# Where the filler products of a head pair stand between the steps of two dependent recurrences

## The chip, the cores and the metric

The kernel runs on one core of one Trainium2 chip. The metric is the device time of one execution in microseconds. Three runs of the kernel before gave 1929.88, 1930.77 and 1931.48 us (median 1930.77).

## The reference, cut to what matters

One step of a decoder layer over 320 tokens (256 of a prompt, 8 sequences of 8 sampled tokens): an adaptive norm, a projection of 2048 to 4384 columns (`w_in`), a mixer of which half is causal pooling and half is RWKV-7 over 16 heads of 64, an output projection (`w_out`), a second norm and a top-2 mixture of 16 experts. The change concerns the RWKV part:

```
def step(S, inp):
    rt, wt, kt, vt, at, bt = inp
    sa = jnp.einsum('bhij,bhj->bhi', S, at)
    S = S * wt[:, :, None, :] + sa[..., None] * bt[:, :, None, :] + vt[..., None] * kt[:, :, None, :]
    return S, jnp.einsum('bhij,bhj->bhi', S, rt)
```

## The kernel before, in words

Everything is float32. The work stands in stages: `phase_a` (norm, first parts of the conditioning product), `phase_b` (projection, pooling and RWKV), `phase_mix` (output projection, router, experts). Each stage is a block in which every engine has a program of its own, written out by hand in order; semaphores hold the programs together.

In `phase_b` the 16 heads are worked on as 8 pairs; the two heads of a pair sit in the two halves of the 128 partitions. TensorE's program for one pair is the function `pair` (from line 757). Pair 0 and pair 7 are written out with constant semaphore values, pairs 1 to 6 are a loop on the engines, whose waits compare with registers. The 320 tokens are cut into 5 chunks of 64 (4 of the prompt, 1 that holds the samples). Within a chunk the recurrence is rewritten as a triangular system; its inverse is built by doubling, and only the 4 prompt chunks are then walked in order.

Two parts of `pair` are chains in which engines hand over to each other:

- The inverse levels (lines 823 to 839), `LEVELS` = 5 of them. In level n TensorE makes the product z of `abd` and `inv` (20 small matmuls), ScalarE copies it from PSUM to `zbd` in two copies (line 1017), TensorE makes the product e of `invt` and `zbd` and then its mirror image et (line 816 for all three), VectorE puts e into `inv` (line 1177, one instruction), and the next level's z needs that. From et VectorE updates `invt` (two instructions), which the next level's e needs. Level 5 has no e. I call the gap between z and e the z-gap, the place behind et the e-gap.
- The scan (lines 859 to 894), 4 steps. A step adds the state's part to two sums (lines 865 and 869), ScalarE copies one out (line 1024), TensorE makes u (line 875), VectorE and ScalarE copy a half of it each to `uv` (lines 1226 and 1026), TensorE makes the new state (line 885) and an output product (line 890), VectorE stores the state (line 1232), and the next step begins. I call the places before u, behind u and behind line 890 the G-gap, the U-gap and the ST-gap. In step 3 a larger product (line 880) also stands behind u.

Into these gaps, and others, the program puts filler: products that no chain of this pair waits for. For pairs 0 to 6 they are the projection columns of the next pair (`project`, line 691), for pair 7 the first part of the output projection (`mixed`, line 704). A pair has 48 of them (45 in pair 7), and one filler product is two products of 128x64 by 128x320, one for each half of the array; each shows as two MATMUL records, so a filler product is 4 records. `fill(n)` takes the next n from the list; the order of the list never changes. How many go in each gap is written by hand in the constants of line 408, in the order of the gaps: F_Z for the z-gap, F_E for the e-gap, F_G, F_U and F_ST for the scan.

Of the kernel before, what the change touches and what calls it, by code (L numbers as in the profile page):

```python
# [404 lines left out]

F_PREP, F_VT, F_TOK, F_Z, F_E, F_G, F_U, F_ST, F_Y, F_SCAN, F_END = 8, 2, 3, 2, 1, 1, 1, 1, 1, 4, 2
N_DVE, N_POOL = 42, 8
NPRE = 11  # L410
LEVELS = 5
# [1605 lines left out]
```

## Time and profile before

| | |
|---|---|
| median of 3 runs | 1930.77 us |
| profiled execution, its own time | 1937.04 us |
| its span | 1935.5 us |
| TensorE busy | 1789.1 us, 92% of the span |
| head pairs (from 291 to 758 us) | 467 us of the span |
| stage with the experts (from 1020 us) | 915.5 us |

Times in the rows are microseconds from the start of the span unless a duration is marked ns. TensorE has two rows of records: PEld, the load of the stationary operand, and PE, the products. A merged row gives the start of its first instruction, the time to the end of its last one, and how many there are. A product's duration includes its way through the array, so that neighbouring records overlap: how long the array is held by something is read from the distance between starts, not from the durations. "128*64" is the part of the array in use.

### The profile page before, as it was taken

To read this page: it belongs to the slowest core of one execution; us is meant where nothing else is said; L and a number is where in the kernel's file an instruction comes from. 1 tells how busy PE (TensorE), PEld (TensorE's weight loads), DVE (VectorE), ACT (ScalarE), POOL (GpSimd) and SP (SyncE) were. 2 spreads that over 40 slices of the span, in tenths; PEclk is the share of its full clock that TensorE was granted. 3 is DMA by queue.
4 is the path that set the end of the run, shared out by engine and by line. 5 is a ranking of instruction groups with operands and counts; after the bars stand their busy time and mean duration, and the time that the engine had idled before them with its cause. 6 is when DMAs were issued, how large, how long until landed. Compare 5 with 4: busy or idle time off the path is not lost.

```text
span 1935.5 us, 28983 instructions
## 1 busy us (share of the span) xinstructions
PE 1789.1 (92%) x11605; PEld 920.7 (48%) x11605; DVE 538.0 (28%) x1245; ACT 334.2 (17%) x715; POOL 322.5 (17%) x474
## 2 busy tenths in 40 slices
PE   4659999999999998898698999999999999999996
PEld 1217656555565555575343353443534435354352
DVE  2134225565545653112310211211111120211203
ACT  2001122233323332002301011010111000111012
POOL 0021011122202222000000220403113040130403
PEclk9669999999999999899699999999999999999998
DMA  9795365667656671853089999999999999999992
GB/s 299 257 339 169 74 182 169 214 192 244 189 162 215 202 224 45 240 177 127 1 336 428 428 427 428 428 428 429 422 428 429 428 428 427 428 428 429 428 426 107
DMA packets 191111, 573.93 MB, mean 297 GB/s; under 512 B 10691, under 2 KB 114461, under 8 KB 165363
## 3 DMA queue, kind: packets, MB, share of 16 engines
q1 hardware_dynamic: 187230, 563.76, 75.9%
q0 software_dynamic: 3200, 6.20, 1.1%
q10 hardware_dynamic: 631, 3.27, 0.6%
q8 instruction: 35, 0.57, 0.1%
q14 instruction: 15, 0.12, 0.0%
HBM read 567.78 MB, written 5.65 MB: 296 GB/s over the span
## 4 chain that ended last, share of the span: by engine, by line
PE 38%; DMA 6%; issue 4%; POOL 1%; ACT 1%; DVE 0%; POOLq 0%; SPq 0%; DVEq 0%
PE PS L1776 17%; PE PS L1809 10%; DMA ring<-in_w_up 6%; PE PS L1744 5%; PE PS L1763 4%; PE PS L1753 1%; POOL x L1983 1%; PE PS L1799 1%; ACT xs L1833 0%; ACT xs L1832 0%; POOLq L1695 0%; POOL pw L1969 0%; SPq L1329 0%; DVE x L1943 0%; DVE xt L1891 0%
## 5 line engine op out<-in xcount | busy, mean ns | idle before, releaser
L1776 PE MATMUL PS<-ring,xt 128*64 128x512 f32 x2048 | 493.3, 605 | 26.5 <-DMA ring<-in_w_up 25.1
L1776 PEld LDWEIGHTS PS<-ring,xt 128*64 128x64 f32 x2048 | 194.7, 138 | 291.4 <-issue 247.7
L1983 POOL TENSOR_TENSOR x<-x,tmp 128x512 f32<-128x512 f32 (+1 forms) x96 | 125.2, 1308 | 668.9 <-DVE tmp L1900 668.9
L1809 PE MATMUL PS<-ring,att 128*64 128x512 f32 x1024 | 227.5, 593 | 0.0
L691 PE MATMUL PS<-ring 128*64 128x320 f32 x1344 | 217.8, 437 | 0.0
L1809 PEld LDWEIGHTS PS<-ring,att 128*64 128x64 f32 x1024 | 116.8, 137 | 95.6 <-issue 58.3
L1900 DVE TENSOR_TENSOR tmp<-PS,catT 128x512 f32<-128x512 f32 (+1 forms) x96 | 66.1, 689 | 299.8 <-PE PS L1763 296.2
L364 PE MATMUL PS<-ring,silT 128*32 128x512 f32 x768 | 110.8, 703 | 39.4 <-DMA ring<-in_w_ada 36.4
L1911 DVE TENSOR_TENSOR sgt<-sgt,PS 64x1024 f32<-64x1024 f32 x16 | 19.4, 1213 | 425.9 <-ACT sgt L1839 425.9
L1428 PE MATMUL PS<-catT,ring 128*128 128x320 f32 x416 | 115.6, 440 | 8.6 <-DMA ring<-in_w_out 8.6
L1744 PE MATMUL PS<-h,pick 128*64 128x512 f32 x408 | 108.5, 606 | 10.0 <-DVE pick L1881 10.0
L1763 PE MATMUL PS<-ysb,pwt 128*128 128x512 f32 (+1 forms) x192 | 105.5, 636 | 5.4 <-DVE tmp L1900 2.8
L691 PEld LDWEIGHTS PS<-ring 128*64 128x64 f32 x1344 | 81.7, 137 | 59.1 <-issue 24.5
L1839 ACT ACTIVATE sgt<-PS 64x1024 f32<-64x1024 f32 x16 | 16.3, 1017 | 540.1 <-PE PS L1776 540.1
L724 PE MATMUL PS<-ring 128*128 128x320 f32 (+1 forms) x352 | 99.1, 441 | 6.4 <-DVEq L394 6.4
L1969 POOL TENSOR_SCALAR pw<-slotw,d,w 128x64 f32<-128x64 f32 x96 | 55.4, 593 | 281.2 <-issue 177.5
L1428 PEld LDWEIGHTS PS<-catT,ring 128*128 128x128 f32 x416 | 80.2, 194 | 42.8 <-issue 11.3
L724 PEld LDWEIGHTS PS<-ring 128*128 128x128 f32 (+1 forms) x352 | 64.7, 186 | 39.1 <-issue 11.5
L1744 PEld LDWEIGHTS PS<-h,pick 128*64 128x64 f32 x408 | 40.9, 139 | 74.0 <-issue 63.9
L1850 ACT COPY ysb<-PS 64x1024 f32<-64x1024 f32 x32 | 32.2, 1007 | 212.8 <-PE PS L1809 212.6
L364 PEld LDWEIGHTS PS<-ring,silT 128*32 128x32 f32 x768 | 22.3, 120 | 97.4 <-issue 65.9
L1763 PEld LDWEIGHTS PS<-ysb,pwt 128*128 128x128 f32 (+1 forms) x192 | 28.2, 173 | 77.1 <-issue 66.2
(418 smaller groups left out, 1714.5 us busy)
## 6 DMA issues: line engine op xcount, KB each, us to landing
ring<-in_w_gate SPq DMA_DIRECT2D x64, 2048.0 KB, 12.5
ring<-in_w_up SPq DMA_DIRECT2D x64, 2048.0 KB, 16.3
ring<-in_w_down SPq DMA_DIRECT2D x64, 2048.0 KB, 15.7
ring<-in_w_ada SPq DMA_DIRECT2D x48, 2048.0 KB, 8.2
ring<-in_w_in SPq DMA_DIRECT2D x34, 1024.0 KB, 7.3
ring<-in_w_out SPq DMA_DIRECT2D x16, 1024.0 KB, 7.6
x_a<-in_x_prompt ACTq DMA_DIRECT2D x2, 1024.0 KB, 8.5
sraw<-in_state_wkv POOLq DMA_DIRECT2D x8, 256.0 KB, 7.7
```

Of the source, the lines that this page charges most:

```text
L364: m = nc.tensor.matmul(psum[32 * g:32 * g + 32, :], silT[:, kt, :], abuf[:, u, k, :], start=(kt < 4), stop=(kt >= KT - 4))
L691: m = nc.tensor.matmul(PS[r, j, 0:T], wbuf[:, j, k, r], hT[:, k, :], start=(k == 0), stop=(k == KT - 1), skip_group_check=True)
L724: m = nc.tensor.matmul(PS[0:n, q % 4, 0:T], wbuf[:, q % 3, k, 0:n], hT[:, k, :], start=(k == 0), stop=(k == KT - 1))
L1428: m = nc.tensor.matmul(PS[:, j, 0:T], wo[:, j, k, :], catT[:, k, :], start=(k == 0), stop=(k == KT - 1))
L1744: m = nc.tensor.matmul(PS[C * (c % 2):C * (c % 2) + C, 4 + c // 2, :], pick[:, i, :], h2[:, i, 512 * c:512 * c + 512], start=(i == 0), sto ...
L1763: nc.tensor.matmul(PS[0:n_, 2 + r % 2, :], pwt[:, t0:t0 + n_], ysb[:, c, :], start=True, stop=True).then_inc(t_sc, 1)
L1776: m = nc.tensor.matmul(PS[C * g:C * g + C, c, :], xt[:, 4 * q + k, :], unit(2 * q + g, FE)[:, k, 512 * c:512 * c + 512], start=(q == 0 and ...
L1809: m = nc.tensor.matmul(PS[C * (c % 2):C * (c % 2) + C, 4 + c // 2, :], att[:, 2 * q + k, :], unit(u, D)[:, k, 512 * c:512 * c + 512], star ...
L1850: m = nc.scalar.copy(ysb[side[h], c::2, :], PS[side[c], 4:6, :])
L1900: nc.vector.tensor_tensor(tmp[0:n_, r % 2, :], PS[0:n_, 2 + r % 2, :], gtm[0:n_, i // 2, 512 * c:512 * c + 512], ALU.mult).then_inc(sc_ev, 1)
L1969: m = nc.gpsimd.tensor_scalar(pw[:, k, i, :], slotw[:, :], d01[:, k, i:i + 1], w01[:, k, i:i + 1], ALU.is_equal, ALU.mult)
L1983: nc.gpsimd.tensor_tensor(xx, xx, tmp[0:n_, r % 2, :], ALU.add).then_inc(x_ok, 1)
```

## The change

Four constants of one line. A level's three filler products all stand in its z-gap, and none is left behind et; in a scan step two stand in the G-gap, none in the U-gap, and one stays in the ST-gap (steps 0 to 2). The sums per level and per step are the same, so every other gap gets the same filler products as before.

```diff
-F_PREP, F_VT, F_TOK, F_Z, F_E, F_G, F_U, F_ST, F_Y, F_SCAN, F_END = 8, 2, 3, 2, 1, 1, 1, 1, 1, 4, 2
+F_PREP, F_VT, F_TOK, F_Z, F_E, F_G, F_U, F_ST, F_Y, F_SCAN, F_END = 8, 2, 3, 3, 0, 2, 0, 1, 1, 4, 2
```

## Rows read from the trace of the kernel before

**Rows 1.** The page, busy time by engine.
```profile
PE 1789.1 (92%) x11605; PEld 920.7 (48%) x11605; DVE 538.0 (28%) x1245; ACT 334.2 (17%) x715; POOL 322.5 (17%) x474
```

**Rows 2.** Windows by stage: engines' busy time, granted TensorE clock, DMA share, GB/s.
```profile
291.00:757.98 466.98, 466.61 (x5895) 268.54 (x5895) 256.56 (x593) 147.09 (x380) 89.99 (x137) 1.00 0.59 187
757.98:1020.00 262.02, 226.51 (x961) 137.84 (x959) 50.50 (x171) 43.01 (x94) 18.98 (x37) 0.90 0.52 177
1020.00:1935.50 915.50, 870.85 (x3763) 391.15 (x3762) 148.91 (x263) 104.32 (x150) 187.03 (x208) 0.98 0.97 411
```

**Rows 3.** Groups by line: filler products of pairs 0 to 6.
```profile
L691 PE MATMUL PS<-ring 128*64 128x320 f32 x1344 | 217.8, 437 | 0.0
```

**Rows 4.** Timeline of pair 1: first z, level 2 whole, end of levels.
```profile
356.07 0.80 PE L816 MATMUL PS<-inv,abd 128*64 128x64 f32 x20
...
359.74 0.78 PE L816 MATMUL PS<-inv,abd 128*64 128x64 f32 x20
...
360.32 1.28 PE L691 MATMUL PS<-ring 128*64 128x320 f32 x8
360.56 0.85 ACT L1017 COPY zbd<-PS 64x320 f32<-64x320 f32 x2 [2.79 <-PE PS L816]
...
361.54 0.80 PE L816 MATMUL PS<-zbd,invt 128*64 128x64 f32 x20
...
362.17 0.76 PE L816 MATMUL PS<-invt,zbd 128*64 128x64 f32 x20
362.50 0.52 DVE L1177 COPY_PREDICATED inv<-lvl_n,PS 128x320 f32<-128x320 int32 x1 [1.16 <-PE PS L816]
...
362.75 0.72 PE L691 MATMUL PS<-ring 128*64 128x320 f32 x4
363.07 0.84 PEld L816 LDWEIGHTS PS<-inv,abd 128*64 128x64 f32 x20 [0.17 <-DVE inv L1177]
...
363.29 0.76 PE L816 MATMUL PS<-inv,abd 128*64 128x64 f32 x20
...
373.29 1.06 PE L844 MATMUL PS<-ra,s0t 128*64 128x16 f32 x32
```

**Rows 5.** Timeline of pair 0 (written out): first z, end of levels.
```profile
295.66 0.80 PE L816 MATMUL PS<-inv,abd 128*64 128x64 f32 x20
...
312.41 1.06 PE L844 MATMUL PS<-ra,s0t 128*64 128x16 f32 x32
```

**Rows 6.** Timeline of pair 1: the scan, steps 0, 2 and 3.
```profile
377.00 0.76 PE L691 MATMUL PS<-ring 128*64 128x320 f32 x4
...
381.87 0.71 PE L691 MATMUL PS<-ring 128*64 128x320 f32 x4
381.97 0.21 ACT L1024 COPY ring<-PS 128x64 f32<-128x64 f32 x1 [0.68 <-PE PS L865]
...
382.41 0.29 PE L875 MATMUL PS<-ring,invt 128*64 128x64 f32 x4
...
382.53 0.71 PE L691 MATMUL PS<-ring 128*64 128x320 f32 x4
...
382.81 0.22 DVE L1226 COPY uv<-PS 64x64 f32<-64x64 f32 x1 [1.04 <-PE PS L875]
...
383.09 0.34 PE L885 MATMUL PS<-uv,late 128*64 128x64 f32 x4
...
385.64 0.76 PE L691 MATMUL PS<-ring 128*64 128x320 f32 x4
...
386.23 0.28 PE L885 MATMUL PS<-uv,late 128*64 128x64 f32 x4
```

**Rows 7.** Windows: end of pair 7 and of the stage; columns of rows 2.
```profile
750.00:765.00 15.00, 12.00 (x82) 6.00 (x81) 5.99 (x14) 4.19 (x8) 3.15 (x5) 1.00 0.11 20
765.00:775.00 10.00, 6.64 (x31) 3.67 (x32) 0.00 (x0) 2.75 (x2) 5.78 (x12) 0.66 0.64 214
```

## What the change does to the time: the prediction

> **What bounds the kernel now.** The page first: TensorE is busy 92% of the span [rows 1]. The windows by stage say where that matters. In the head pairs, 467 us long, TensorE's records cover 466.6 us at a granted clock of 1.00, while DMA is at 0.59; in the expert stage DMA is at 0.97 and 411 GB/s [rows 2]. So the pairs are TensorE's, the last stage is DMA's. The change touches the pairs alone. What follows them starts after them: TensorE ends its pairs, then the block ends, and the expert weights are only asked for behind that. What the pairs gain or lose should arrive at the end one to one.
>
> A busy share of 99.9% would say that the order inside a pair can't matter. It does not say that, because a product's record includes its way through the array and covers short pauses. Starts tell more. One filler product holds the array for 0.54 us: behind the last filler product of a level the next product starts at 363.29, and the filler started at 362.75 [rows 4]; in the scan it is 381.87 to 382.41, again 0.54 [rows 6]. (The group's busy time over its 336 products, 217.8 / 336 = 0.65 us, is more, since each stretch has the way through the array at its end [rows 3].) The 20 small matmuls of z, e or et hold it for 0.58 us when they follow something without a pause (359.74 to 360.32, 362.17 to 362.75) and 0.63 us when they start on an idle array (361.54 to 362.17) [rows 4]. One level so holds it for about 3 x 0.58 + 3 x 0.54 = 3.36 us, and its period is 363.29 - 359.74 = 3.55 us. Only 0.2 us of a level is idle. The gaps are almost full as they are, and what a different deal costs can be read gap by gap.
>
> **Part 1, the z-gap gets a third product.** The chain through the gap: z starts at 359.74, ScalarE copies from 360.56 for 0.85 us to 361.41, e starts at 361.54 [rows 4]. That is 1.80 us from z to e. TensorE's own work in it is 0.58 + 2 x 0.54 = 1.66 us, so two filler products fit. Three make 0.58 + 3 x 0.54 = 2.20 us, and 2.25 us where z starts on an idle array, which it will (part 2). TensorE takes its instructions in order, so e waits for the third product however early the copy is done: e comes 2.25 us after z. What is late next is TensorE itself; ScalarE's copy has 0.5 us to spare.
>
> **Part 2, nothing behind et.** Now the filler starts at 362.75 and holds the array to 363.29. VectorE's instruction on `inv` runs from 362.50 to 363.02, z's first weights are loaded at 363.07, and its products start at 363.29 [rows 4]: here the filler makes z late by 0.22 us. Without it z starts at about 363.07. The path from e to z is then the way to VectorE, its 0.52 us and 0.05 us to the load. The way is 362.50 - 361.54 = 0.96 us for an e that starts on an idle array; behind filler, e is 0.05 faster (part 1 makes it so), 0.91. Together 1.48, I take 1.49. TensorE has 1.16 us of work in that time, and the rest is idle.
>
> The new period is 2.25 + 1.49 = 3.74 us. From the first z to the product behind the levels (line 844) it is 4 periods, the last z-gap, and et alone: 4 x 3.74 + 2.25 + 0.58 = 17.79 us. Before it is 373.29 - 356.07 = 17.22 us in pair 1 [rows 4] and 312.41 - 295.66 = 16.75 us in pair 0 [rows 5]. The written-out pairs have cheaper waits behind the copy; since filler will hide the waits in both, the new figure holds for both. Levels: +0.57 us in each of 6 looped pairs, +1.04 us in each of 2 written-out ones (pair 7's filler has the same shape).
>
> **Part 3, the G-gap gets a second product.** In step 2 ScalarE's copy ends at 381.97 + 0.21 = 382.18, and u starts at 382.41, when the one filler product from 381.87 leaves the array [rows 6]. The gap is full already. The second product puts u at 382.95: +0.54 us. Step 0's filler at 377.00 stands behind a piece of the conditioning product and nothing it waits for is late, so it is +0.54 there too. Four steps, +2.16 us.
>
> **Part 4, nothing in the U-gap.** From u at 382.41, VectorE's copy runs 382.81 to 383.03 and the state's product starts at 383.09; the filler from 382.53 would have left the array at 383.07 [rows 6]. The copy binds as late as the filler does, so in steps 0 to 2 taking the filler away gives nothing: u to state stays 0.68 us, of which some 0.5 are now idle. In step 3 the product of line 880 stands in the gap and the copy is covered by it; the filler there runs 385.64 to 386.23 [rows 6] and is pure work, so its going gives 0.54 us back. The scan costs 2.16 - 0.54 = +1.62 us in each pair.
>
> **Does anything later in the pair take it up?** Only if TensorE now waits behind the scan for something that does not move with it. The records of the pairs without a pause, 99.9% of them, speak for none [rows 2]. ScalarE and VectorE work off the same semaphores and move along; loads run at 0.59 of the DMA engines with a shorter need per us than before. I cost all of this at nothing. Its bounds: TensorE's uncovered time in the pairs is 466.98 - 466.61 = 0.4 us in all, so at most that comes back; if the conditioning loads were late instead it would show as new waits at line 364.
>
> **Sum.** 6 x (0.57 + 1.62) + 2 x (1.04 + 1.62) = 13.1 + 5.3 = 18.5 us (from the unrounded terms). The profiled execution would go from 1937.04 to 1955.5 us, its span from 1935.5 to about 1954. The median before lies 6.3 us below the profiled execution; the sum is of differences within the pairs and goes on top of it: 1930.8 + 18.5 = 1949.3 us, +1.0%.
>
> The one term not shown by a row is how e starts behind three products and two waits. From below, the waits cost nothing: in step 3 the two waits behind the filler were met long before, and the next product starts 0.59 us after the filler, 0.54 and the 0.05 of an idle start [rows 6]. From above, they cost what shows behind the copy today, 361.54 - 361.41 = 0.13 us [rows 4], in 5 levels of 6 looped pairs: +3.9 us, 1953.2. I take nothing, by the nearer row.
>
> **Rivals.**
>
> A. The waits behind the filler are not hidden: 1953.2 us, as just worked out. For it: the loop's waits do cost something today (17.22 against 16.75 us). Against it: step 3.
>
> B. The levels cost nothing. If z starts 0.22 us earlier and the third product overlaps the copy's end better than the starts say, the two even out, and the scan alone remains: 8 x 1.62 = 13.0 us, 1943.8 us. Against it: 2.20 us of work don't go into 1.80.
>
> C. Faster. The place is the gap between z and e: if TensorE's filler held the array for less than its starts say, so that a product put in there were free, each level would keep its 1.80 us there and gain 0.22 us in 4 e-gaps and 0.54 us behind the last et; with the scan's G-gap free too, its last step gains 0.54. That is 0.88 + 0.54 + 0.54 = 1.96 us a pair, 15.7 in all, 1915.1 us. It decides at whether the chain through the z-gap is longer than TensorE's own work: it would have to be 2.20 us and is 1.80. ScalarE's copies would have to take 1.25 us in place of 0.85. The trace is against it in every level and both kinds of gap.
>
> D. The clock. In the pairs it is 1.00, and still 1.00 in a window with TensorE busy 12.00 of 15 us; it is 0.66 only in one with 6.64 of 10 [rows 7]. The change adds pauses of about 0.5 us, well inside the first. If they cost the pairs a mean of 0.90 as in the stage behind them [rows 2], that would be 467 x (1 / 0.90 - 1) = 52 us, 2001 us. The Trainium skill, page "TensorE: Matmul & The Clock Gate", section "Loop structure matters more than you think", speaks for this one: whether products stay at full speed is set by how densely the loop issues them. No row here shows a pause of this length cost anything; by that rule alone the time would be rival D's, by the rows it is the forecast's.
>
> That the change does not do what it says can be left aside: the filler list is the same and only taken from at other places.
>
> **Chances.** Forecast 0.84, A 0.05, B 0.07, C 0.02, D 0.02. The range reaches from just below B to A's end: 1943.5 to 1953.2. What a measurement of this kernel can tell from no change is 0.2%, 3.9 us. All but C, and a bare mix of C and B, are slower by more: slower 0.96, same 0.02, faster 0.02.
>
> **What would show it.** In the changed kernel's timeline: a period of the levels near 3.74 us in all pairs, with e exactly where the third filler product leaves the array and a pause of some 0.3 us before z; 12 records of filler in a row in each level; in the scan 8 in a row, u 1.08 us after the first of them, and u to state still 0.68 us with a pause. From the first z of pair 0 to that of pair 1 it is 63.1 us in place of 356.07 - 295.66 = 60.4 [rows 4, 5]. The stages behind it unchanged in length. It would be wrong if e came less than 2.1 us after z, if the period of the looped levels did not grow, or if the clock in the pairs fell below 1.00.

## The result

The changed kernel takes 1951.12 us in the median against 1931.12 us for the kernel before, run beside it: ratio 1.0101, 95% interval 1.0082 to 1.0121, that is +15.8 to +23.4 us. One of the changed kernel's four executions took 6457.22 us, at a granted clock of 0.32; it counts in the median 1951.12 but not in the ratio, and the other three (1949.62, 1950.26, 1951.99) have a median of 1950.26 us. The prediction was 1949.3 us, +18.5. The changed kernel's profiled execution took 1950.26 us, with a span of 1948.7.

The page first, busy time by engine, against [rows 1].

```profile
PE 1793.5 (92%) x11605; PEld 935.5 (48%) x11605; DVE 538.0 (28%) x1245; ACT 334.7 (17%) x715; POOL 323.0 (17%) x474
```

The page hardly shows the change: TensorE is still busy 92% of the span and 4.4 us more in all, though 18 us were lost in the pairs. The windows say more, with the columns of [rows 2]: first the pairs, from the first z to the end, then the stage with the experts.

```profile
291.91:773.70 481.79, 466.62 (x5858) 276.77 (x5854) 254.75 (x589) 148.37 (x382) 90.17 (x137) 1.00 0.57 180
...
1033.00:1948.70 915.70, 871.86 (x3758) 392.39 (x3754) 148.92 (x263) 103.48 (x150) 187.33 (x208) 0.98 0.97 410
```

The window of the pairs in [rows 2] begins 4.7 us ahead of the first z. From its first z to the end of its pairs, the kernel before reads:

```profile
295.66:759.50 463.84, 462.68 (x5858) 266.42 (x5854) 254.90 (x590) 148.28 (x382) 89.99 (x137) 1.00 0.59 187
```

TensorE's records left 463.84 - 462.68 = 1.2 us of it uncovered; now 481.79 - 466.62 = 15.2 us are uncovered, at a granted clock that is still 1.00. That is 14.0 of the 18.0 us lost. The other 3.9 are in the busy time itself (466.62 against 462.68 for the same products): a record outlasts the time in which its product holds the array, so it covers the first part of the pause behind it, and the pauses are longer than the uncovered time says. The stage with the experts has kept its length: from the first product of line 1776 to the end it is 1935.5 - 968.1 = 967.4 us before and the same, 1948.7 - 981.3 = 967.4 us, now. (The windows of 915.5 and 915.7 us say little by themselves, since their starts, 1020 and 1033 us, were chosen by hand.)

How long are the pairs? Two views of single lines tell it, by the first and last start (us) that they print: z's first start opens the stage and the first transpose of line 933 closes it. The kernel before:

```profile
L816 PE MATMUL PS<-inv,abd x800: 219/222/270, 295.7 to 735.8; 128*64 128x64 f32 x160
...
L933 PE MATMUL PS<-ident,zlast x27: 192/272/277, 759.6 to 764.6; 128*9 128x128 f32 x26, 32*9 32x32 f32 x1
```

The changed kernel:

```profile
L816 PE MATMUL PS<-inv,abd x800: 222/222/270, 291.9 to 748.5; 128*64 128x64 f32 x160
...
L933 PE MATMUL PS<-ident,zlast x27: 218/273/421, 773.8 to 779.1; 128*9 128x128 f32 x26, 32*9 32x32 f32 x1
```

759.6 - 295.7 = 463.9 us before, 773.8 - 291.9 = 481.9 us after: +18.0 us. I call this distance the pair stage. What stands ahead of it took 3.8 us less in this execution and what stands behind it 1.0 us less (1175.9 and 1174.9 us), neither of which the change touches; so the spans differ by only 13.2 us. The outer stages scatter: over the ten traces kept here the first z starts anywhere from 288.0 to 301.0 us. Each kernel has only one trace, so its pair stage is measured once, but its parts repeat: in this kernel the levels take 17.73 or 17.74 us in each of the 8 pairs and the scan 11.72 us, and parts that an experiment leaves alone come out within 0.01 us in another trace. That is why the pair stage is the better yardstick below.

Now the timeline of pair 1, the first z, level 2 whole and the end of the levels, against [rows 4]:

```profile
354.92 0.80 PE L816 MATMUL PS<-inv,abd 128*64 128x64 f32 x20
...
358.65 0.80 PE L816 MATMUL PS<-inv,abd 128*64 128x64 f32 x20
...
359.28 1.79 PE L691 MATMUL PS<-ring 128*64 128x320 f32 x12
359.50 0.85 ACT L1017 COPY zbd<-PS 64x320 f32<-64x320 f32 x2 [2.88 <-PE PS L816]
...
360.90 0.75 PE L816 MATMUL PS<-zbd,invt 128*64 128x64 f32 x20
...
361.48 0.75 PE L816 MATMUL PS<-invt,zbd 128*64 128x64 f32 x20
361.81 0.51 DVE L1177 COPY_PREDICATED inv<-lvl_n,PS 128x320 f32<-128x320 int32 x1 [1.36 <-PE PS L816]
362.37 0.66 PEld L816 LDWEIGHTS PS<-inv,abd 128*64 128x64 f32 x20 [0.28 <-DVE inv L1177]
...
372.65 1.06 PE L844 MATMUL PS<-ra,s0t 128*64 128x16 f32 x32
```

Read from starts: the three filler products hold the array from 359.28 to 360.90, 1.62 us, while ScalarE's copy has been done since 360.35. z to e is 2.25 us in place of 1.80. VectorE is done at 362.32, z's weights load at once, and in front of them the array is idle for 0.31 us: et's hold ends at 361.48 + 0.58 = 362.06. e to z is 1.47 us in place of 1.75. The period is 3.72 us and the levels take 372.65 - 354.92 = 17.73 us in place of 17.22. Pair 0, written out, has the same 17.73 us where it had 16.75 [rows 5]:

```profile
291.91 0.80 PE L816 MATMUL PS<-inv,abd 128*64 128x64 f32 x20
...
309.64 1.06 PE L844 MATMUL PS<-ra,s0t 128*64 128x16 f32 x32
```

The scan of pair 1, steps 0, 2 and 3, and the first product behind it, against [rows 6]:

```profile
376.36 1.30 PE L691 MATMUL PS<-ring 128*64 128x320 f32 x8
...
382.31 1.25 PE L691 MATMUL PS<-ring 128*64 128x320 f32 x8
382.41 0.21 ACT L1024 COPY ring<-PS 128x64 f32<-128x64 f32 x1 [0.68 <-PE PS L865]
...
383.39 0.29 PE L875 MATMUL PS<-ring,invt 128*64 128x64 f32 x4
...
383.79 0.22 DVE L1226 COPY uv<-PS 64x64 f32<-64x64 f32 x1 [1.58 <-PE PS L875]
...
384.07 0.34 PE L885 MATMUL PS<-uv,late 128*64 128x64 f32 x4 [0.40 <-DVE uv L1226]
...
387.15 0.34 PE L885 MATMUL PS<-uv,late 128*64 128x64 f32 x4
...
388.08 0.66 PE L371 MATMUL PS<-ident,ring 128*128 128x128 f32 x4
```

u starts 1.08 us after the filler began and 0.77 us after ScalarE's copy was done (382.62). From u to the state's product it is 0.68 us, as before, but now TensorE's row itself shows the pause: idle 0.40 us until VectorE. In the kernel before, the product behind the scan is this one:

```profile
387.10 0.66 PE L371 MATMUL PS<-ident,ring 128*128 128x128 f32 x4
```

From the scan's first filler it was 387.10 - 377.00 = 10.10 us, and is 388.08 - 376.36 = 11.72 us: +1.62.

### The profile page after: what moved, and what is told of

Read it like the earlier page. It is cut to its first block, busy times and chain, and to the rows that moved or that the text cites. A ratio compares the mean times of both kernels' runs of the same rounds, so it can differ in the third digit from the quotient of the medians.

```text
span 1948.7 us, 28983 instructions
## 1 busy us (share of the span) xinstructions
PE 1793.5 (92%) x11605; PEld 935.5 (48%) x11605; DVE 538.0 (28%) x1245; ACT 334.7 (17%) x715; POOL 323.0 (17%) x474
## 4 chain that ended last, share of the span: by engine, by line
PE 38%; DMA 6%; issue 4%; POOL 1%; ACT 1%; DVE 0%; POOLq 0%; SPq 0%; DVEq 0%
PE PS L1776 17%; PE PS L1809 10%; DMA ring<-in_w_up 6%; PE PS L1744 5%; PE PS L1763 4%; PE PS L1753 1%; POOL x L1983 1%; PE PS L1799 1%; ACT xs L1833 0%; ACT xs L1832 0%; POOLq L1695 0%; POOL pw L1969 0%; SPq L1329 0%; DVE x L1943 0%; DVE xt L1891 0%
## 5 line engine op out<-in xcount | busy, mean ns | idle before, releaser
L691 PE MATMUL PS<-ring 128*64 128x320 f32 x1344 | 206.8, 436 | 0.0
L691 PEld LDWEIGHTS PS<-ring 128*64 128x64 f32 x1344 | 86.3, 137 | 71.8 <-issue 21.4
```

Source lines behind the costliest of these rows:

```text
L691: m = nc.tensor.matmul(PS[r, j, 0:T], wbuf[:, j, k, r], hT[:, k, :], start=(k == 0), stop=(k == KT - 1), skip_group_check=True)
```

## The experiments

All were timed beside the kernel before. The pair stage is read from each run's own trace as above, between the first start of z and that of the transpose of line 933 (932 in e5 and e6, 934 in e8, whose edits move the lines); it was 463.9 us in the kernel before. All times are in us.

| run | z, e; G, U | from, to | pair stage | against before | expected | timed ratio (95% interval) |
|---|---|---|---|---|---|---|
| the change | 3, 0; 2, 0 | 291.9 to 773.8 | 481.9 | +18.0 | +18.5 | 1.0101 (1.0082 to 1.0121) |
| e1 | 3, 0; 1, 1 | 289.9 to 758.9 | 469.0 | +5.1 | +5.0 | 1.0010 (0.9992 to 1.0028) |
| e2 | 2, 1; 2, 0 | 288.0 to 764.9 | 476.9 | +13.0 | +13.0 | 1.0081 (1.0053 to 1.0110) |
| e3 | 2, 0; 1, 1 | 301.0 to 775.8 | 474.8 | +10.9 | +11.9 | 1.0037 (1.0021 to 1.0053) |
| e4 | 2, 1; 0, 2 | 291.5 to 763.2 | 471.7 | +7.8 | +8.4 | 1.0047 (1.0024 to 1.0070) |
| e7 | 1, 2; 1, 1 | 289.5 to 775.1 | 485.6 | +21.7 | +22 | 1.0122 (1.0081 to 1.0163) |
| e5 | 2, 1; 1, 1, waits reordered | 298.2 to 762.7 | 464.5 | +0.6 | -2.9 | 1.0003 (0.9982 to 1.0024) |
| e6 | 3, 0; 2, 0, waits reordered | 292.9 to 774.8 | 481.9 | +18.0 | +18 | 1.0094 (1.0061 to 1.0128) |
| e8 | 2, 1; 1, 1, one wait before e | 289.7 to 750.9 | 461.2 | -2.7 | -2.8 | 0.9977 (0.9951 to 1.0002) |

**e1 and e2: one half of the change each.**

```diff
-F_Z, F_E, F_G, F_U = 2, 1, 1, 1
+F_Z, F_E, F_G, F_U = 3, 0, 1, 1    # e1, the levels alone
+F_Z, F_E, F_G, F_U = 2, 1, 2, 0    # e2, the scan alone
```

> Only the levels are changed (3 filler products in the z-gap, none behind et); the scan is as before. Theory (a filler product holds the array 0.54 us wherever it stands, and the levels and the scan cost separately): from the first z to the product behind the levels 17.73 us in every pair, +0.51 in looped and +0.98 in written-out ones, 6 x 0.51 + 2 x 0.98 = +5.0 us; the scan keeps its length. Rival (the levels cost nothing, the scan alone costs): 0.0 us. Rival (part of the 18 us arises only where both changes meet, from loads or copies that come late): a sum of this run and the one with the scan alone that falls short of 18 us.

> Only the scan is changed (2 filler products in the G-gap, none in the U-gap); the levels are as before. Theory: +0.54 us in each of 4 G-gaps, -0.54 us in step 3's U-gap, +1.62 us a pair, 8 x 1.62 = +13.0 us; levels stay at 17.22 and 16.75 us. Rival (the U-gap gives something back in steps 0 to 2 too, 0.1 us each): +10.6 us.

The lines that bound the pair stage, e1 and then e2:

```profile
L816 PE MATMUL PS<-inv,abd x800: 222/222/270, 289.9 to 735.2; 128*64 128x64 f32 x160
...
L933 PE MATMUL PS<-ident,zlast x27: 218/273/421, 758.9 to 764.7; 128*9 128x128 f32 x26, 32*9 32x32 f32 x1
```

```profile
L816 PE MATMUL PS<-inv,abd x800: 219/222/270, 288.0 to 739.5; 128*64 128x64 f32 x160
...
L933 PE MATMUL PS<-ident,zlast x27: 192/272/278, 764.9 to 770.0; 128*9 128x128 f32 x26, 32*9 32x32 f32 x1
```

469.0 and 476.9 us: +5.1 and +13.0, together 18.1, which is the change's 18.0. The two halves don't influence each other (e1's scan takes 10.10 us in every pair as before, e2's levels 17.22 and 16.76), and the scan holds 72% of the cost. The timed interval of e2, +10.2 to +21.3 us, holds its 13.0; that of e1, -1.5 to +5.4 us, holds its 5.1 only near its end and by itself does not tell it from nothing. Rival B (the levels cost nothing) falls by the pair stage, not by the timed ratio of e1.

**e3: the filler behind et taken away, not moved into the z-gap.**

```diff
-F_Z, F_E = 2, 1
+F_Z, F_E = 2, 0
```

> The filler product behind et is taken out of all 5 levels and not put in the z-gap; the 5 of a pair fall to its end, where they stand in a row and hide nothing. Theory: e to z shrinks to the way to VectorE, 0.96 + 0.52 + 0.05 = 1.53 us, z to e is 1.83 us in the loop (an idle start of z) and 1.75 written out; first z to the product behind the levels 16.0 us in looped and 15.5 us in written-out pairs, 1.2 us less than before, but 5 x 0.54 = 2.70 us more at the end: +1.5 us a pair, about +11.9 us. Rival (the filler behind et costs the chain nothing, so its going gains only the last one's 0.54 us): 8 x (2.70 - 0.54) = +17.3 us.

Levels of 15.98 us in looped pairs and 15.50 in written-out ones (16.0 and 15.5 expected): the filler behind et does hold up the next z, and without it a level is shorter. But the product then needs a place, and at the end of pairs 0 to 6 it costs its full 0.54 us: from first z to the next pair's first z, 61.86 us in pair 0 in place of 60.41. The pair stage grew by 10.9 us, 1.0 less than expected; the rival had 17.3. Most of the shortfall is in pair 7, which grew by 0.7 us in place of 1.5, and there "hide nothing" was wrong: in the kernel before TensorE idles 0.88 us ahead of line 933 (the row below), and in e3 four of the moved products (16 records of line 704 from 773.48 us) fill that pause. Timed it is +4.1 to +10.2 us, and the 10.9 of the trace lies just above that interval (the medians lie 10.5 apart), so the timing supports the direction but not the exact size. The row of the kernel before:

```profile
759.59 1.91 PE L933 MATMUL PS<-ident,zlast 128*9 128x128 f32 x16 [0.88 <-issue]
```

**e4 and e7: the other way round.**

```diff
-F_Z, F_E, F_G, F_U = 2, 1, 1, 1
+F_Z, F_E, F_G, F_U = 2, 1, 0, 2    # e4, the scan
+F_Z, F_E, F_G, F_U = 1, 2, 1, 1    # e7, the levels
```

> The scan the other way round: none in the G-gap, 2 in the U-gap; levels as before. Theory (a gap costs what is longer, its chain or its array work): in steps 1 to 3 u comes 0.15 us sooner, when ScalarE's copy lands, and the state's product 0.52 us later in steps 1 and 2 and 0.54 in step 3; step 0 gives 0.54 and takes 0.46. Together -0.08 + 2 x 0.37 + 0.39 = +1.05 us a pair, +8.4 us. Rival (only the G-gap is full, and a product put elsewhere is free): -0.15 x 3 - 0.54 a pair, -8 us.

> The levels the other way round: 1 filler product in the z-gap, 2 behind et; the scan as before. Theory: z to e stays at its chain, 1.80 us in the loop and 1.70 written out; e to z becomes array work, 0.63 + 0.58 + 2 x 0.54 = 2.29 us; first z to the product behind the levels 20.0 us in looped and 19.4 us in written-out pairs: 6 x 2.80 + 2 x 2.67 = +22 us. Rival (what costs is an empty gap, whichever it is, at the same price as the change's): +5 us.

The pair stage grew by 7.8 and 21.7 us. In e7 the idle stretch has moved to where the filler is missing; level 2 of its pair 1:

```profile
356.85 0.78 PE L816 MATMUL PS<-inv,abd 128*64 128x64 f32 x20
357.43 0.74 PE L691 MATMUL PS<-ring 128*64 128x320 f32 x4
358.64 0.80 PE L816 MATMUL PS<-zbd,invt 128*64 128x64 f32 x20 [0.48 <-ACT zbd L1017]
359.27 0.76 PE L816 MATMUL PS<-invt,zbd 128*64 128x64 f32 x20
359.85 1.25 PE L691 MATMUL PS<-ring 128*64 128x320 f32 x8
360.93 0.76 PE L816 MATMUL PS<-inv,abd 128*64 128x64 f32 x20
```

One filler product in the z-gap leaves TensorE idle for 0.48 us until ScalarE; e comes 1.79 us after z, the bare chain. The two behind et make e to z 2.29 us. (The levels then take 19.91 us in looped pairs and 19.45 in written-out ones.) In e4, u waits 0.20 us for ScalarE's copy, and the second product behind u makes the state's product late; a pair grows by 0.97 us where 1.05 was expected. So both directions lose: of the deals tried with the same sum, 2 and 1 is the best for a level and 1 and 1 for a scan step. None in the z-gap and three behind et was not run.

**e5 and e6: the order of the waits.** Rival A said that TensorE's waits ahead of e still cost time behind three filler products. I had explained the shorter levels of the written-out pairs by their constant waits. Here the wait on ScalarE's copy is put last; in level 1 a wait that stood between e and et moves ahead of e with it.

```diff
 fill(F_Z)
-pe.wait_ge(z_cp, 5 * i + n)
 pe.wait_ge(bd_ok, 6 * i + n)
 if n == 1:
     pe.wait_ge(mm2_ev, i + 1)
+    pe.wait_ge(mm0_ev, i + 1)
+pe.wait_ge(z_cp, 5 * i + n)
 ... (e)
-if n == 1:
-    pe.wait_ge(mm0_ev, i + 1)
```

> The kernel before with its filler constants; only the order of TensorE's waits ahead of e changes: the waits on VectorE's masks (met long before) stand ahead of the wait on ScalarE's copy, which comes last. Theory (in the looped pairs each wait behind the copy costs about 0.08 us, since in the loop its value is worked out in a register, while 0.05 us is left where values are constants): e comes 0.05 us after the copy in all pairs. Levels 2 to 5: -0.08 us each, level 1: -0.17, -0.49 us in each of 6 looped pairs, nothing in the 2 written-out ones: -2.9 us. Levels of the looped pairs 17.22 to 16.75 us. Rival (a wait costs the same wherever it stands): 0.0 us.

> The changed kernel (3, 0 and 2, 0) with the same reordering of the waits ahead of e. Theory (behind three filler products the waits are hidden, whatever their order): no difference from the changed kernel, levels 17.73 us in all pairs, +18 us against the kernel before. Rival (the waits cost in the changed kernel as well): 2.9 us less, +15 us, levels 17.3 us in looped pairs.

e6 came out as expected, +18.0 us: behind three filler products the waits cost nothing in either order, and rival A falls. e5 did not. Its levels take 17.15 us in every pair, where 16.75 had been expected: the looped pairs gained 0.07 us (from 17.22) and the written-out ones lost 0.40 (from 16.75). A level of pair 0 in the kernel before, with ScalarE's copy ending at 300.82 and e's first weights loaded at 300.87:

```profile
299.97 0.85 ACT L1017 COPY zbd<-PS 64x320 f32<-64x320 f32 x2 [2.61 <-PE PS L816]
...
300.87 0.66 PEld L816 LDWEIGHTS PS<-zbd,invt 128*64 128x64 f32 x20 [0.43 <-ACT zbd L1017]
```

Level 2 of pair 0 in e5:

```profile
302.33 1.28 PE L691 MATMUL PS<-ring 128*64 128x320 f32 x8
302.57 0.85 ACT L1016 COPY zbd<-PS 64x320 f32<-64x320 f32 x2 [2.69 <-PE PS L816]
...
303.54 0.69 PEld L816 LDWEIGHTS PS<-zbd,invt 128*64 128x64 f32 x20 [0.49 <-issue]
303.57 0.80 PE L816 MATMUL PS<-zbd,invt 128*64 128x64 f32 x20
```

ScalarE is done at 303.42 and e starts 0.15 us later (its load 0.12 us later, at 303.54), in a pair whose waits are all constants; there it had been 0.05 us. So a register is not needed for the loss.

**e8: a single wait before e.** The traces also hold the records of TensorE's sequencer, with the semaphore that each one waits for; the printed views leave them out. By them, with two waits ahead of e, one stands on e's first weight load and the other on an instruction of its own ahead, or on a register operation. In the kernel before, the weight load carries the copy's wait in the written-out pairs, and a register operation ahead carries it in the looped ones; in e5 a semaphore instruction ahead carries it in all pairs. e8 puts the other waits between the two filler products.

```diff
-fill(F_Z)
-pe.wait_ge(z_cp, 5 * i + n)
+fill(F_Z - 1)
 pe.wait_ge(bd_ok, 6 * i + n)
 if n == 1:
     pe.wait_ge(mm2_ev, i + 1)
+fill(1)
+pe.wait_ge(z_cp, 5 * i + n)
```

> The kernel before with its filler constants; the waits on VectorE's masks stand between the two filler products of the z-gap, so that the product e has a single wait ahead of it, the one on ScalarE's copy, in both forms of the pair. In the program as compiled the product then carries that wait itself; with two waits, one of them stands in an instruction of its own ahead (a register operation in the loop). Theory (the copy costs 0.05 us to e where the product itself carries its wait, as in the written-out pairs of the kernel before, and 0.12 to 0.13 where an instruction ahead carries it, as in its looped pairs and in all pairs of the run with the reordered waits): z to e 1.70 to 1.73 us in the looped pairs, levels 17.22 to 16.75 us there, 16.75 as before in the written-out ones, -2.8 us in all. Rival (the looped pairs are slower for another reason, their register operations wherever these stand): 0.0 us, levels 17.2 us.

A looped level of e8 (pair 1):

```profile
354.22 1.25 PE L691 MATMUL PS<-ring 128*64 128x320 f32 x8
354.44 0.85 ACT L1018 COPY zbd<-PS 64x320 f32<-64x320 f32 x2 [2.61 <-PE PS L816]
...
355.34 0.66 PEld L816 LDWEIGHTS PS<-zbd,invt 128*64 128x64 f32 x20 [0.43 <-ACT zbd L1018]
355.34 0.80 PE L816 MATMUL PS<-zbd,invt 128*64 128x64 f32 x20
```

The copy ends at 355.29, e starts 0.05 us later. The sequencer's records show the same in all 40 levels of a kernel. Times are from the end of ScalarE's copy to the first product that reads it:

| what carries the wait on the copy | where | levels | to the first product |
|---|---|---|---|
| the product's own first weight load | kernel before, pairs 0 and 7; e8, all pairs | 10; 40 | 0.05 us |
| a register operation ahead | kernel before, looped pairs, levels 2 to 5 | 24 | 0.13 us |
| a fused register operation ahead | kernel before, looped pairs, level 1 | 6 | 0.24 us |
| a semaphore instruction ahead | e5, all pairs | 40 | 0.14 us (0.15 by the rounded rows above) |

The instruction ahead begins 0.04 us after the copy's end, and the weight load follows it 0.08 us later (0.18 us in level 1 of the looped pairs). That is the loss against the 0.05 us of the first kind: 4 x (0.13 - 0.05) + (0.24 - 0.05) = 0.5 us in the levels of a looped pair, the difference between 17.22 and 16.75. The levels of pair 1 take 16.76 us, those of pair 0 16.76, and the pair stage is 2.7 us shorter than before. Timed it is 1926.93 against 1930.94 us, ratio 0.9977 with an interval of 0.9951 to 1.0002: the lowest median of all the kernels here, though the timing alone just fails to tell it from no change. The 2.7 us rest on the trace.

## Why the prediction was right

- What bounds the kernel. The pairs are TensorE's and nothing behind them takes up a delay: the pair stage grew by 18.0 us and the stage with the experts kept its 967.4 us. Shown.
- z to e, 2.25 us forecast: 2.25. The third product goes past the end of ScalarE's copy and decides when e starts. Shown by the timeline, and by e7 from the other side. With it rival C, in which a product put there is free, falls too.
- e to z, 1.49 us forecast: 1.47. Period 3.74: 3.72. Levels 17.79: 17.73, which makes +0.51 and +0.98 us a pair in place of +0.57 and +1.04.
- The scan, +1.62 us forecast: +1.62. The G-gap takes its full 0.54 us per step; the U-gap gives it back in step 3 alone. e2 alone: 13.0 us, as worked out.
- The sum. 6 x (0.51 + 1.62) + 2 x (0.98 + 1.62) = 18.0 us by the measured terms, which is what the pair stage shows; 18.5 had been forecast. The medians lie 20.0 us apart, and 1950.26 us lies 19.1 above the kernel before, both inside the interval; that the rest of 1 to 2 us is anything but the spread of executions is not shown.
- Waits behind the filler at nothing: right, by the equal 17.73 us of looped and written-out pairs and by e6. That written-out pairs have cheaper waits was right too, but the reason I gave ahead of e5, that their values are constants, was wrong: their e carries the copy's wait itself. It changed nothing in the sum, as I had let the filler hide the waits in both forms. The row I took for it was misread in part: the 0.59 us of the filler in step 3 (385.64 to 386.23) I split into 0.54 and an idle start, but the filler stands there straight behind the product of line 880. The same 0.59 us stands behind line 364 (377.00 to 377.59), while in e4 two fillers behind u hold the array 1.08 us ahead of the same two waits (374.10 to 375.18 us, step 0). So the waits were free, and the 0.05 us went with the product in front.
- The profiled execution at 1955.5 us: wrong by 5.2; the profiled execution of before had been a long one and the new one was not (3.8 us ahead of the pairs and 1.0 us behind them). The sum on top of the median was the better of the two statements.
- The clock, rival D: the granted clock stayed at 1.00, the upper of its two levels, in the pairs with 15.2 us of uncovered pauses. The pauses, 0.3 us in a level and 0.39 to 0.45 us between the records of a scan step, cost nothing but themselves. What the prediction drew from the Trainium skill, page "TensorE: Matmul & The Clock Gate", section "Loop structure matters more than you think", went beyond it: the bad loop shown there has a long wait for DMA between products, and no run here has such a one in the pairs.

## What to carry to other kernels

A gap between two dependent instructions holds as much filler as its chain is longer than the array's own work in it, and no more; filler beyond that costs its full time there, while the gap it was taken from gives back only the time by which it had been overfull. Work out both numbers for each gap from the starts, not from the busy share, which stood at 92 or 93% through all of this. Where an engine waits for several things, let the last to arrive be the only wait of the instruction that needs it, and put the others where there is slack.

## What the runs showed of the hardware

- From the end of ScalarE's copy to the first product that waited for it were 0.05 us where the product's first weight load carried the wait itself (written-out pairs of the kernel before, all pairs of e8), and 0.13 to 0.24 us where an instruction ahead carried it (looped pairs of the kernel before, all pairs of e5). The sequencer's records show both kinds in every level; where the filler ran past the copy (the change, e6) the kind made no difference.
- From the start of a filler product to the next start were 0.54 us between products of 128x64 when no wait was open, 0.59 us where the product of line 364 or 880 stood ahead of it, and 0.64 us where the next one used the full array (line 371, 386.46 to 387.10 us in pair 1 of the kernel before). An idle start made the first block of 20 small products 0.05 us longer (0.63 against 0.58 us).
- Pauses of TensorE of 0.3 to 0.45 us, 15.2 us of them in 482 us, left its granted clock at 1.00.
